# Two token mixers: one instruction order for each engine, weight splits placed singly, one buffer moved by 32 bytes

**Profile.** The page is one execution under the profiler, slowest core; times in us unless marked ns, Lnnn a source line. Parts: engine busy times, 40 slices in busy tenths (PEclk is TensorE's granted clock), DMA queues, the critical chain, the costliest instruction groups (busy, mean ns, idle before and its releaser), DMA issues.

```text
span 1499.8 us, 18528 instructions
## 1 busy us (share of the span) xinstructions
PE 1436.1 (96%) x7171; PEld 1203.9 (80%) x7171; DVE 1194.0 (80%) x1288; ACT 1015.5 (68%) x1237; POOL 70.8 (5%) x88
## 2 busy tenths in 40 slices
PE   7888899998998899999999999999999999999997
PEld 6777799997776778888888888888888888888885
DVE  5765554445765679998998999999999999899996
ACT  4645444434644378888887887888778888788874
POOL 1210000000021010000000000000000000000000
PEclk9989899999998899999999999999999999999999
DMA  9430953133720699999999999999999999999970
GB/s 314 179 113 1 349 197 142 57 128 111 268 87 33 231 394 389 379 364 390 381 361 394 380 361 388 383 373 375 386 374 371 387 375 366 390 380 363 393 284 30
DMA packets 187547, 435.77 MB, mean 291 GB/s; under 512 B 7902, under 2 KB 14788, under 8 KB 187460
## 3 DMA queue, kind: packets, MB, share of 16 engines
q1 hardware_dynamic: 183748, 421.93, 76.1%
q0 software_dynamic: 3280, 11.07, 2.5%
q10 hardware_dynamic: 432, 1.57, 0.3%
HBM read 427.19 MB, written 7.37 MB: 290 GB/s over the span
## 4 chain that ended last, share of the span: by engine, by line
PE 92%; DVE 5%; ACT 1%; issue 1%; DMA 0%; SPq 0%; POOL 0%; POOLq 0%; ACTq 0%; DVEq 0%
PE ps L1685 85%; PE ps L2030 2%; PE ps L1775 1%; DVE split L1426 1%; PE ps L1810 1%; DVE E L1264 1%; DVE neg_max L1267 1%; PE ps L1791 1%; PE ps L2005 0%; PE ps L1995 0%; PE ps L1874 0%; PE ps L1841 0%; PE ps L1675 0%; DVE hTs L1426 0%; DMA x<-in_x 0%
## 5 line engine op out<-in xcount | busy, mean ns | idle before, releaser
L1685 PE MATMUL ps<-split,hTs 128*128 128x512 f32 (+2 forms) x3456 | 808.2, 393 | 13.5 <-DVE hTs L1426 6.6
L1685 PEld LDWEIGHTS ps<-split,hTs 128*128 128x128 f32 x3456 | 648.0, 191 | 144.9 <-issue 9.6
L1426 DVE TENSOR_TENSOR split<-ring_a,split 128x1024 fp32r<-128x1024 f32 (+2 forms) x480 | 573.4, 1212 | 114.0 <-ACT split L1007 43.7
L1018 ACT ACTIVATE split<-ring_a 128x1024 fp32r<-128x1024 f32 x384 | 406.4, 1061 | 101.5 <-PE ps L1685 101.4
L1426 DVE TENSOR_TENSOR split<-ring_b,split 128x1024 fp32r<-128x1024 f32 x322 | 388.6, 1223 | 79.5 <-ACT split L1007 43.7
L1685 PE MATMUL ps<-split,acts 128*128 128x512 f32 x1608 | 386.1, 396 | 1.5 <-DVE acts L1426 1.5
L1685 PEld LDWEIGHTS ps<-split,acts 128*128 128x128 f32 x1608 | 300.8, 188 | 73.8 <-DVE acts L1426 1.9
L1018 ACT ACTIVATE split<-ring_b 128x1024 fp32r<-128x1024 f32 x288 | 303.8, 1061 | 76.7 <-PE ps L1685 75.8
L1685 PEld LDWEIGHTS ps<-hTs,split 128*128 128x128 f32 x1056 | 129.1, 194 | 2.2 <-DVE hTs L1426 1.8
L1685 PE MATMUL ps<-hTs,split 128*128 128x256 f32 x1056 | 129.3, 285 | 1.4 <-DVE hTs L1426 1.4
L1007 ACT ACTIVATE split<-ring_a 128x1024 fp32r<-128x1024 f32 x32 | 33.7, 1060 | 48.6 <-PE ps L1685 48.6
(11 more groups left out here) (190 smaller groups left out, 595.3 us busy)
## 6 DMA issues: line engine op xcount, KB each, us to landing
ring_a<-in_w_exp_gate SPq DMA_DIRECT2D x32, 2048.0 KB, 11.0
ring_a<-in_w_exp_up SPq DMA_DIRECT2D x32, 2048.0 KB, 11.3
ring_a<-in_w_exp_down SPq DMA_DIRECT2D x32, 2048.0 KB, 10.7
ring_b<-in_w_exp_gate SPq DMA_DIRECT2D x24, 2048.0 KB, 9.0
ring_b<-in_w_exp_up SPq DMA_DIRECT2D x24, 2048.0 KB, 9.8
ring_b<-in_w_exp_down SPq DMA_DIRECT2D x24, 2048.0 KB, 9.7
ring_a<-in_w_in SPq DMA_DIRECT2D x8, 2048.0 KB, 9.2
ring_a<-in_w_out SPq DMA_DIRECT2D x4, 2048.0 KB, 11.0
```

The costliest lines, as they stand in the source:

```text
L1018: act.activation(ex_unit(v)[0], ex_part(c, u), ACT.Copy).then_inc(hi_done, 1)
L1426: dve.tensor_tensor(dst, src, high.bitcast(F32), ALU.subtract).then_inc(signal, 1)
L1685: ins = pe.matmul(dst, a[ia], b[ib], start=(first and i == 0), stop=(last and i == 2))
```

**Starting point.**

| what | value |
|---|---|
| time, median of 3 runs (range) | 1501.85 us (1500.35 to 1503.35) |
| profiled execution: its own time / its span | 1501.8 us / 1499.8 us |
| mean granted TensorE clock | 0.978 of full speed |
| PE busy / DVE busy / ACT busy | 1436.1 / 1194.0 / 1015.5 us |
| chain that ended last, by engine | PE 92%, DVE 5%, ACT 1%, issue 1% |
| the same by line, the largest | PE matmuls of line 1685: 85% |
| PE busy from 20 to 160 us, and clock | 125.0 of 140 us, 0.93 |
| PE busy from 412 to 550 us, and clock | 121.9 of 138 us, 0.90 |
| PE busy from 700 to 1490 us, and clock | 789.1 of 790 us, 1.00 |

**Reference program.**

```python
for l in range(DEPTH):                       # DEPTH = 2
    h = _rmsnorm(x, g_mix[l])
    z = h @ w_in[l]                          # 1024 x 2724
    ...                                      # z is cut into the inputs of four attentions
    y_a = _mla(cq, ckv, kr, g_q_lat[l], g_kv_lat[l], w_uq[l], w_ukv[l], pos)
    y_b = _dilated_attention(_rope(heads(q_b), pos), _rope(heads(k_b), pos), heads(v_b))
    y_c = _forgetting_attention(heads(q_c), heads(k_c), heads(v_c), f_c + b_forget[l])
    y_d = _differential_attention(q_d, k_d, v_d, lam, g_diff_sub[l], lam_init, pos)
    x = x + jnp.concatenate([y_a, y_b, y_c, y_d], axis=-1) @ w_out[l]
    h = _rmsnorm(x, g_ffn[l])
    x = x + (_swiglu(h, ...) if l % 2 == 0 else _moe(h, ...))
return _rmsnorm(x, g_final)
```

**Change tried.**

`MIXER`, `HIGH_AT`, `LOW_AT` and the step table made from them go. PE, ACT and DVE each get a list of their own; a step now is one tile, one batch or one weight unit, so that one split (`H.n` on ACT, `L.n` on DVE) can stand between two attention steps. In the lists, Z and W are weight units, S scores, T transposes, V the product with the values, M mask, X exponentials, P the copies of the transposes, C combine, I the reciprocal of the sums (a function of its own now), O the output, YL/YH the split of the transposed y, WE the last two units. The work of each step stays the same. The first split of the feed-forward part (`N`) is placed one unit at a time as well. Besides, `half_neg` grows from 8 to 16 floats in each partition, which moves all that is allocated behind it by 32 bytes, `ring_b` and the expert activations (`acts`) included.

```diff
-MIXER = ["Z00", "Z01", "Z10", "Z11", "LT", "Z20", "LM", "Z21", "QD", "F1", "J0", "Z30", "Z31", "J1", "F2",
-         "Z40", "J2", "QA", "Z41", "J3", "Z50", "J4", "QB", "CS", "Z51", "J5", "QC", "J6", "Y0", "W0", "J7",
-         "W1", "J8", "W2", "YB", "J9", "W3", "J10", "W4", "YC", "W5"]
...
+PE_ORDER = """
+Z.0.0 Z.0.1 Z.1 Z.2.0 Z.2.1 Z.3 Z.4.0 Z.4.1 Z.5 Z.6 Z.7 LT.0 LT.1 Z.8.0 Z.8.1 Z.9 LM.0 LM.1 Z.10 Z.11
+QD.0 QD.1 Z.12.0 Z.12.1 Z.13 S.0 Z.14 S.1 Z.15 S.2 Z.16.0 T.0.0 Z.16.1 Z.17 T.1.0 V.0 QA.0 QA.1 Z.18 QA.2 QA.3 Z.19
+S.3 T.2.0 V.1 Z.20.0 Z.20.1 Z.21 T.3.0 S.4 V.2 QB.0 QB.1 Z.22 CS Z.23 T.4.0 S.5 V.3 T.4.1 QC.0 QC.1 S.6 QC.2 T.5.0 QC.3
+V.4 S.7 Y0.0 Y0.1 T.6.0 V.5 W.24 T.6.1 W.25 S.8 T.7.0 V.6 W.26 W.27 YB T.8.0 V.7 T.8.1 W.28 V.8 YC.0 W.29 YC.1 WE.0 WE.1
+""".split()
+DVE_START = ("turned.0 turned.1 L.0 hTl.0 turned.2 hTl.1 turned.3 L.1 hTl.2 hTl.3 L.2 L.3 LAMS".split(),
+             "turned.0 turned.1 hTl.0 turned.2 hTl.1 turned.3 hTl.2 hTl.3 L.2 L.3".split())
+DVE_ORDER = """
+L.4 L.5 L.6 L.7 EMPTY LAT L.8 L.9 LAMB LTe.0 LTe.1 L.10 L.11 RD.0 RD.1 L.12 L.13 RA.0 RA.1 QDe.0 QDe.1 FG L.14 L.15
+M.0 L.16 M.1 C.0 L.17 F2 C.1 L.18 M.2 L.19 O.0 QAe.0 QAe.1 QAe.2 QAe.3 C.2 L.20 L.21 M.3 O.1 L.22 L.23 M.4 QBe.0 O.2 QBe.1 CSe
+L.24 L.25 ND I.3 M.5 O.3 QCe.0 QCe.1 M.6 QCe.2 QCe.3 I.4 O.4 YL.0 YL.1 L.26 L.27 M.7 I.5 O.5 M.8 I.6 O.6 L.28 L.29 YL.2
+I.7 O.7 L.30 L.31 I.8 O.8 YL.3 N.0 YL.4 N.1 X.0 X.1 X.2 X.3
+""".split()
+ACT_START = ("H.0 hTh.0 hTh.1 H.1 hTh.2 H.2 hTh.3 SQ.0 SQ.1 H.3".split(),
+             "H.0 H.1 hTh.0 hTh.1 hTh.2 H.2 hTh.3 SQ.0 SQ.1 H.3".split())
+ACT_ORDER = """
+H.4 E.0.0 H.5 E.0.1 H.6 H.7 LAM H.8 H.9 E.1.0 E.1.1 H.10 H.11 LMq.0 LMk.0 LMq.1 H.12 LMk.1 H.13 E.2.0 E.2.1 H.14 H.15 FX
+H.16 H.17 X.0 E.3.0 E.3.1 X.1 P.0.0 H.18 H.19 P.1.0 X.2 H.20 H.21 E.4.0 E.4.1 P.2.0 X.3 H.22 H.23 P.3.0 X.4 H.24 H.25
+E.5.0 E.5.1 P.4.0 P.4.1 X.5 H.26 H.27 P.5.0 X.6 YH.0 YH.1 P.6.0 P.6.1 X.7 P.7.0 X.8 H.28 H.29 YH.2 P.8.0 P.8.1 H.30 H.31
+YH.3 N.0 YH.4 N.1
+""".split()
...
-        half_neg = sb("half_neg", [P, 8])
+        half_neg = sb("half_neg", [P, 16])
...
-                for step in MIXER:
...
+                for text in PE_ORDER:
+                    step, at = step_of(text)
+                    if step == "Z":
+                        z_unit(at[0], at[1:] or range(TILES))
+                    elif step == "W":
+                        w_unit(at[0])
...
```

More of the change, by code:

```diff
@@ L101, with step_of @@
 MIX_UNITS = 4 * NZ + len(W_UNITS)
-assert sum(len(u) for u in STEP_UNITS.values()) == MIX_UNITS
+def step_of(text):
+    name, *at = text.split(".")
+    return name, [int(n) for n in at]
 BATCH = {"LT": (0, 1), "QD": (2, 3), "QA": (4, 5, 6, 7), "QB": (8, 9), "CS": (10,), "QC": (11, 12, 13, 14),
@@ L893, in norm, with mixer_high @@
                     expert_chunk(0, 0, 2, 4)
[L895 to L906, removed]
+            def mixer_high(l, j):
+                v = mixer_unit(l, j)
+                n, _, wid, src = mixer_part(l, j)
+                if n == 0:
+                    act.wait_ge(z0_in[j], 16)
+                else:
+                    act.wait_ge(slot_in[chunk_slot(n)], landed[n])
+                if v >= UNITS:
+                    act.wait_ge(unit_done, v + 1 - UNITS)
+                act.activation(as_block(ex_unit(v, 2 * wid)[0], 2), src, ACT.Copy).then_inc(hi_done, 1)
             def mixer(l):
@@ L935, in exps @@
                     ins.then_inc(exp_done[l], 1)
[L937 to L957, removed]
-                        else:
-                            act.activation(yTs[:, 0, 4:6, tok], src, ACT.Copy).then_inc(yh_done[l], 1)
@@ L961, in mixer, with pt_copy @@
-                norm_in(l)
-                for step in MIXER:
[L963 to L972, removed]
+                def pt_copy(k, b):
+                    act.wait_ge(pt_ps[l], pt_done(k) - pt_batches(k) + b + 1)
+                    act.activation(pT[:, k % 2, 4 * b:4 * b + 4, :],
+                                   ps[:, 7, :].rearrange("p (b n) -> p b n", b=4),
+                                   ACT.Copy).then_inc(pt_ev[l], 1)
@@ new lines, in y_high @@
+                def y_high(n):
+                    step, t = Y_STEPS[n]
+                    b = BATCH[step][t]
+                    act.wait_ge(bt_ps[l], b + 1)
+                    ks, bank = Y_COLS[step], ps[:, 2 + b % 2, :]
+                    tok = slice(t * P, (t + 1) * P)
+                    src = bank[:, 0:len(ks) * P].rearrange("p (c n) -> p c n", c=len(ks))
+                    if step == "YB":
+                        act.activation(yTs[:, 0, 2:4, :], bank.rearrange("p (c n) -> p c n", c=2),
+                                       ACT.Copy).then_inc(yh_done[l], 1)
+                    elif step == "Y0":
+                        act.activation(yTs[:, 0, 6:8, tok], src[:, 0:2], ACT.Copy, scale=g_sub[:, l:l + 1])
+                        act.activation(yTs[:, 0, 0:2, tok], src[:, 2:4], ACT.Copy).then_inc(yh_done[l], 1)
+                    else:
+                        act.activation(yTs[:, 0, 4:6, tok], src, ACT.Copy).then_inc(yh_done[l], 1)
@@ new lines, in latent_products @@
+                def latent_products(step, t):
+                    if step == "LMq":
+                        act.wait_ge(lm_ps[l], 2 * t + 1)
+                        act.activation(qA[:, t, :], ps[:, LM_BANK[t], 0:HEADS * QK_A], ACT.Copy).then_inc(uq_done[l], 1)
+                    else:
+                        act.wait_ge(lm_ps[l], 2 * t + 2)
+                        kv = ps[:, LM_BANK[t] + 1, :].rearrange("p (h d) -> p h d", h=HEADS)
+                        act.activation(kA[:, t, :, 0:NOPE], kv[:, :, 0:NOPE], ACT.Copy)
+                        act.activation(vA[:, t, :].rearrange("p (h d) -> p h d", h=HEADS),
+                                       kv[:, :, NOPE:], ACT.Copy).then_inc(ukv_done[l], 1)
@@ new lines, in mixer @@
+                for text in ACT_START[l] + ACT_ORDER:
+                    step, at = step_of(text)
+                    if step == "H":
+                        mixer_high(l, at[0])
+                    elif step == "hTh":
+                        high_hT(2 * l, at[0])
+                    elif step == "SQ":
+                        if l == 0:
+                            act.wait_ge(x_in[at[0]], 16)
+                        else:
+                            act.wait_ge(x_done, 2 * (2 * l - 1) + at[0] + 1)
+                        squares(2 * l, at[0])
+                    elif step == "E":
+                        z_chunk(at[0], at[1])
+                    elif step == "LAM" and l == 0:
@@ L973, in mixer @@
                         act.wait_ge(lam_sum, 1)
                         act.activation(lam_s[:, :, :], lam_s[:, :, :], ACT.Exp).then_inc(lam_exp, 1)
[L975 to L987, removed]
+                    elif step in ("LMq", "LMk"):
+                        latent_products(step, at[0])
+                    elif step == "FX":
@@ L990, in mixer @@
                         act.activation(fg[:, 4], fg[:, 3], ACT.Ln, bias=1.0).then_inc(f_log[l], 1)
[L991 to L996, removed]
+                    elif step == "X":
+                        exps(at[0])
+                    elif step == "P":
+                        pt_copy(at[0], at[1])
+                    elif step == "YH":
+                        y_high(at[0])
+                    elif step == "N" and l == 0:
+                        dense_chunk("g", 0, at[0], at[0] + 1)
+                    elif step == "N":
+                        expert_chunk(0, 0, at[0], at[0] + 1)
             def dense_chunk(kind, s, first=0, last=4):
@@ L1154, in turned @@
                                   ALU.mult).then_inc(hT_done, 1)
[L1156 to L1164, removed]
             def token_rows(n, t):
@@ L1186, in norm_route, with mixer_low @@
                     turned(3, b)
[L1188 to L1195, removed]
+            def mixer_low(l, j):
+                v = mixer_unit(l, j)
+                _, _, wid, src = mixer_part(l, j)
+                high, lo = ex_unit(v, 2 * wid)
+                dve.wait_ge(hi_done, v + 1)
+                low(as_block(lo, 2), src, as_block(high, 2), lo_done)
             def rope(v, n, half, t):
@@ L1324, in norm_d, with y_low @@
                                           ALU.mult).then_inc(yd_done[l], 1)
[L1326 to L1331, removed]
[L1332 to L1341 removed]
+                def y_low(n):
+                    step, t = Y_STEPS[n]
+                    dve.wait_ge(yh_done[l], n + 1)
+                    ks, bank = Y_COLS[step], batch(BATCH[step][t])
+                    tok = slice(t * P, (t + 1) * P)
+                    src = bank[:, 0:len(ks) * P].rearrange("p (c n) -> p c n", c=len(ks))
+                    if step == "YB":
+                        low(yTs[:, 1, 2:4, :], bank.rearrange("p (c n) -> p c n", c=2), yTs[:, 0, 2:4, :], bt_done[l])
+                    elif step == "Y0":
```

(235 more changed lines are left out.)

124 lines of the change are left out of this document (10 added, 114 removed).

**Predicted.** PE was taken to bound the kernel, with 92% of the chain of waits. Per mixer, 8.5 + 1 us of waits and 4.5 us of clock less 1 us gave 13 us, 26 us for two: 1476 us, between 1462 and 1490.

**Outcome.** New time over old: 0.9685, so faster.

The changed kernel takes 1454.97 us (median of 4 runs, 1451.5 to 1455.9) against 1501.27 us before: the ratio is 0.9685, 95% interval 0.9666 to 0.9705, so it is faster by 46.3 us. The profiled execution took 1455.09 us, its span is 1453.1 us and the mean granted clock 0.988 (0.978 before).

The account below looks back on a forecast made before the run.

Parts of the forecast that it names:

- 8.5 us of waits: In each mixer, PE's waits of 3.6, 3.2 and 1.9 us go almost whole, filled by independent units: 8.5 us.
- 4.5 us of clock: In each mixer, fewer PE pauses win back three stretches at the slower clock, 1.5 us each: 4.5 us.
- the moved buffer: Worth nothing visible, since PE does not wait for those that write acts.
- let DVE and ACT only follow: Busy for about 90 and 70 us of a mixer, DVE and ACT can follow PE's filled gaps.
- the chain through y: From the last D and A outputs through y to W: 1 us of 3.6 us of PE waits won.
- new waits: New small waits in each mixer take 1 us off the 14 us won, leaving 13 us.
- The feared way to a slower time: A fixed DVE or ACT list makes PE wait, some 3 us at two places per mixer: 1508 us; slower 0.07.

**Why the prediction was wrong in its size.**

The direction and the place were right: the mixers' pauses on PE were filled, and what they won reached the end. The changed kernel took 1454.97 us against 1501.27 us, 46.3 us less, where 26 us were forecast: 13 us for each of the two mixers, 8.5 us of waits and 4.5 us of clock, and nothing for the moved buffer. All three terms were too small: the waits gave 12.6 and 11.5 us, the clock 7.3 and 8.5 us, and the buffer about 5 us. The main cause of the gain is that the three orders were changed together so that PE hardly stands still in the attention parts: with the orders alone changed and the buffers in their old places the kernel took 1461.32 us, 39.7 us less than before. That it takes the lists together is shown by these times (the first four with the buffers moved):

| orders | time, us | second attention part, us | idle on PE, us | granted clock |
|---|---|---|---|---|
| all three new | 1454.97 | 91.72 | 3.19 | 1.00 |
| new on PE alone | 1474.98 | 101.96 | 7.77 | 0.93 |
| new on DVE and ACT alone | 1504.78 | 117.45 | 17.89 | 0.88 |
| all new, two pauses put back on PE | 1467.76 | 96.44 | 7.64 | 1.00 |
| all three new, buffers in their old places | 1461.32 | 91.84 | 3.26 | 1.00 |
| all old, buffers in their old places | 1501.27 | 111.75 | 14.69 | 0.91 |

- The prediction put the gain down to PE's list, and let DVE and ACT only follow, since they are busy for about 90 and 70 us of a mixer. That step failed. With DVE and ACT in the old order the kernel took 1474.98 us, 20.0 us more, half of what the orders bring: a mask came 9.6 us after the one before it, behind a 3.26 us wait and two splits, and PE waited 4.71 us for it. PE's list did remove the largest waits (those before the first scores and in the chain through y fell from 3.6 and 3.6 us to nothing and 0.6 us with it alone), but the old lists behind it made this new one. PE's list alone, with the buffer moved, won 26.0 us, the number forecast for all of the change; that is chance, as some 5 us of it are the buffer's. The lists of DVE and ACT were not put back one at a time, so their shares stay open. Busy shares say that an engine has room; when it delivers is set by its list.
- The waits were to give 8.5 us for each mixer: 3.6, 3.2 and 1.9 us almost whole, 1 us of the 3.6 us in the chain from the last outputs through the split of y to the first W unit, less 1 us for new waits. Measured: 17.05 - 4.42 = 12.6 us in the first attention part and 14.69 - 3.19 = 11.5 us in the second. In the second the first two went whole and the third fell to 1.2 us; the chain through y fell from 2.4 + 1.2 to 0.7 us instead of to 2.6; and smaller waits that the sum left out, 2.4 us in all, fell to 1.2 us.
- The clock was to give 4.5 us for each mixer, three stretches of 1.5 us. Measured: busy time of PE from 97.48 to 90.14 us in the first attention part, 7.3 us, and from 97.06 to 88.53 us in the second, 8.5 us. In the second the three stretches of weight units behind the first scores, the A transposes and the cumulative sums were rightly sized (slowed by 1.5, 1.2 and 1.6 us); what the sum left out is a fourth stretch (12 matmuls in 4.70 instead of 2.97 us) and the A transposes themselves, 1.06 to 1.09 us for four instead of 0.60 to 0.64, 1.8 us together.
- The moved buffer was forecast to be worth nothing visible, because PE does not wait for those that write acts. That argument looked at the wrong side: PE itself reads acts, and its products with it took 5.67 instead of 5.76 us for 24. With acts alone moved in the old kernel the time fell by 4.6 us (ratio 0.9970, 0.9959 to 0.9981); with the orders changed and the buffers left in place it was 1461.32 us; moved by 64 bytes instead of 32, the 5.76 us came back.

The rest is small: the second mixer's projections won 1.9 us, mostly a 1.72 us wait for a split, the dense part won 0.7 us, and the first stretch lost 1.2 us. So 26 us lacked 5.3 us for the experts, 4.1 + 3.0 us of waits, 2.8 + 4.0 us of clock, and about 1.4 us in the other stages (1.9 + 0.7 - 1.2): together 20.7 us, which with the 26 us makes the 46.7 us between the two spans.

The feared way to a slower time, a fixed list on DVE that holds PE up, did not occur with the three lists together, but it is real: the new lists of DVE and ACT under PE's old order made a new wait of 5.9 us in each mixer and took 1504.78 us, slower than the old kernel. The prediction's price for it, 3 us at two places in each of two mixers, makes 12 us and so 1514 us, not the 1508 us that it gave.

**What to carry to other kernels.**

When engines with fixed orders feed each other, fill the pauses of the bounding engine and then follow each of its waits to the list of the engine that ends it: here PE's list was worth half of what the orders gained by itself, and the other lists without it made the kernel slower. Where the trace shows a lower granted clock behind pauses, count every instruction slowed there, transposes too; it gave 8.5 us here beside 11.5 us of waits. Look at where a buffer that TensorE reads over and over begins: 32 bytes of padding were worth 5 us.

The Trainium skill, "Perfetto Trace Analysis", section "Optimizing Scalar/DVE Operations", says of ScalarE and VectorE that do not limit the kernel but cause bubbles elsewhere that breaking up instructions may let work be done sooner. No run here shows that, as the instructions kept their size. What the runs show is the order alone: with the weight splits placed singly between DVE's other steps, the second mask began 3.6 instead of 9.6 us after the first.

**What the runs showed of the hardware.**

- The place of acts goes with TensorE's pace in the products that hold it as the stationary operand: 396 ns a matmul where it begins 32 bytes off a multiple of 64 (the kernel before, and the one moved by 64 bytes: 395), and 392 ns where it begins on one. Three places were measured. The products with hTs, a buffer that did not move, kept theirs: 48 matmuls of the expert stage took 11.17 us before and 11.18 us after. The weight loads keep their 188 ns in both; no run here shows in which step of the engine the 4 ns arise.
- Idle time alone does not tell the granted clock. 7.77 us of idle time with one pause of 4.71 us went with a clock of 0.93 over the second attention part, 7.64 us with pauses of 2.9 and 1.5 us with 1.00, that is 2.4 GHz throughout; in the first attention part of that kernel the same two pauses went with 0.98 and a stretch of 36 matmuls slowed from 8.46 to 9.70 us. A share below 1.00 is a mean of stretches at 2.4 GHz and at 1.2 GHz. The Trainium skill, "TensorE: Matmul & The Clock Gate", section "What's actually happening", says that the throttled state is the default and activity releases it; the trace agrees, as at the same work the clock was 1.00 where PE stood idle for 3.19 us and 0.91 where it did for 14.69 us.
